# Conditioning tiles of the first feed-forward in slots of their own, and gate rows by one transpose, a row in DRAM and a load into all partitions

**Profile.** How to read it: one execution, slowest core, us unless ns; L and a number is a source line. 1 busy time by engine, 2 the same in 40 slices (tenths; PEclk the granted TensorE clock), 3 DMA queues, 4 the chain that set the end, 5 groups by cost and what they waited for, 6 DMA issues and landing times.

```text
span 1870.1 us, 23040 instructions
## 1 busy us (share of the span) xinstructions
PE 1833.5 (98%) x8864; PEld 1543.4 (83%) x8864; DVE 1338.6 (72%) x1432; ACT 895.5 (48%) x1145; POOL 149.4 (8%) x308
## 2 busy tenths in 40 slices
PE   6999999999999999999999999999999999999998
PEld 6888877887888888899989788888888888888886
DVE  5998888888888888788666768787555555544444
ACT  4688543444444344554446546444444444444443
POOL 0000012211120000000000000111111121200000
PEclk9999999999999999999999999999999999999999
DMA  9998899999999999678882575999777776655553
GB/s 375 407 395 273 284 333 320 346 341 341 337 323 342 328 325 329 234 227 259 283 278 80 188 262 153 332 305 306 231 204 202 203 208 201 206 195 192 193 194 131
DMA packets 246123, 498.65 MB, mean 267 GB/s; under 512 B 26503, under 2 KB 37117, under 8 KB 245757
## 3 DMA queue, kind: packets, MB, share of 16 engines
q1 hardware_dynamic: 235408, 486.67, 77.6%
q0 software_dynamic: 9728, 9.98, 1.7%
q10 hardware_dynamic: 876, 0.53, 0.1%
HBM read 485.04 MB, written 2.10 MB: 260 GB/s over the span
## 4 chain that ended last, share of the span: by engine, by line
PE 85%; DVE 6%; DMA 4%; DVEq 2%; ACT 2%; issue 1%; SPq 0%; ACTq 0%
PE pair L1515 25%; PE pair L1517 25%; PE pair L1516 25%; PE pair L1564 2%; PE pair L1567 2%; PE pair L1566 2%; DMA raw<-in_w_up 2%; DVE w_lo L958 1%; DMA start_raw<-in_w_ada 1%; DVE start_acc L1000 1%; PE tps L1598 1%; DVE acc L972 1%; DVEq L999 1%; ACT w_hi L589 1%; DMA raw<-in_w_down 1%
## 5 line engine op out<-in xcount | busy, mean ns | idle before, releaser
L589 ACT ACTIVATE w_hi<-raw 128x1024 fp32r<-128x1024 f32 x634 | 668.0, 1056 | 866.1 <-PE pair L1517 396.0
L958 DVE TENSOR_TENSOR w_lo<-raw,w_hi 128x1024 fp32r<-128x1024 f32 x634 | 768.3, 1216 | 409.0 <-ACT w_hi L589 406.7
L1515 PE MATMUL pair<-w_hi,h_hi 128*128 128x512 f32 (+1 forms) x1656 | 645.7, 390 | 8.0 <-DVE w_lo L958 6.6
L1517 PE MATMUL pair<-w_hi,h_lo 128*128 128x512 f32 (+1 forms) x1656 | 642.8, 388 | 0.0
L1516 PE MATMUL pair<-w_lo,h_hi 128*128 128x512 f32 (+1 forms) x1656 | 642.5, 388 | 0.0
L1515 PEld LDWEIGHTS pair<-w_hi,h_hi 128*128 128x128 f32 x1656 | 311.2, 188 | 74.8 <-DVE w_lo L958 9.1
L1517 PEld LDWEIGHTS pair<-w_hi,h_lo 128*128 128x128 f32 x1656 | 311.2, 188 | 64.0
L1516 PEld LDWEIGHTS pair<-w_lo,h_hi 128*128 128x128 f32 x1656 | 311.4, 188 | 62.5
L972 DVE SCALAR_TENSOR_TENSOR acc<-raw,c_col,acc 128x1024 f32<-128x1024 f32 x210 | 269.8, 1285 | 25.6 <-DMA raw<-in_w_ada 6.9
L1515 PE MATMUL pair<-w_hi,hid_hi 128*128 128x512 f32 x704 | 274.9, 391 | 0.5 <-DVE w_lo L958 0.5
L1517 PE MATMUL pair<-w_hi,hid_lo 128*128 128x512 f32 x704 | 274.0, 389 | 0.0
(11 more groups left out here) (215 smaller groups left out, 908.1 us busy)
## 6 DMA issues: line engine op xcount, KB each, us to landing
raw<-in_w_ada SPq DMA_DIRECT2D x224, 512.0 KB, 4.5
raw<-in_w_gate SPq DMA_DIRECT2D x176, 512.0 KB, 4.5
raw<-in_w_up SPq DMA_DIRECT2D x176, 512.0 KB, 5.0
raw<-in_w_down SPq DMA_DIRECT2D x176, 512.0 KB, 4.7
start_raw<-in_w_ada SPq DMA_DIRECT2D x64, 512.0 KB, 9.1
raw<-in_w_in SPq DMA_DIRECT2D x56, 512.0 KB, 4.5
raw<-in_w_o SPq DMA_DIRECT2D x32, 512.0 KB, 4.3
y<-y POOLq DMA_DIRECT2D x304, 32.0 KB, 3.7
```

What stands on the lines that cost most here:

```text
L589: nc.scalar.activation(w_hi[:, w % HI_RING, :, 0:n], raw[:, r % RING, :, 0:n], ACT.Copy).then_inc(hi_ready, 1)
L958: nc.vector.tensor_tensor(w_lo[:, r % RING, :, 0:n], raw[:, r % RING, :, 0:n], w_hi[:, w % HI_RING, :, 0:n], ALU.subtract).then_inc(raw_us ...
L1515: nc.tensor.matmul(o, hi, wh, start=first and kk == 0, stop=False, skip_group_check=added)
L1517: ins = nc.tensor.matmul(o, lo, wh, start=False, stop=last and kk == 1, skip_group_check=added)
```

**Old kernel.**

| what | value |
|---|---|
| median of 3 runs | 1875.02 us |
| profiled execution | 1871.93 us, its span 1870.1 us |
| TensorE matmul busy | 1833.5 us, 98% |
| VectorE busy | 1338.6 us, 72% |
| ScalarE busy | 895.5 us, 48% |
| DMA moved | 498.65 MB, mean 267 GB/s |
| `raw<-in_w_ada` loads | 224 of 512 KB |

**Reference program.**

```python
cond = silu(c)
mod = cond @ w_ada + b_ada
sh1, sc1, gt1, sh2, sc2, gt2, sh3, sc3, gt3 = split(mod, 9)
h = modulate(rmsnorm(x, g_ffn1_pre), sh1, sc1)            # h * (1 + scale) + shift
y = rmsnorm((silu(h @ w1_gate) * (h @ w1_up)) @ w1_down, g_ffn1_post)
x = x + 0.5 * gt1 * y
h = modulate(rmsnorm(x, g_mix_pre), sh2, sc2)
y = hybrid_mixer(h, ...)                                  # two attention groups, then @ w_o
x = x + gt2 * rmsnorm(y, g_mix_post)
h = modulate(rmsnorm(x, g_ffn2_pre), sh3, sc3)
y = rmsnorm((silu(h @ w2_gate) * (h @ w2_up)) @ w2_down, g_ffn2_post)
x = x + 0.5 * gt3 * y
```

**Patch.** In the first feed-forward's gate, up and down products conditioning tiles no longer take a slot of the ring. They go to eight other slots, laid over memory that is free at the time (the end of the hidden activations, half of `y`, and `h_hi` once the gate and up products are done): four slots during the gate and up products, two for the first eight weight tiles of the down projection, four after that. Weight tiles keep the ring of eight for themselves there. Everywhere else the order of slots is as before.

A gate row is made by one transpose of g_col into 16 x 128, one ScalarE copy, a store of 8 KB to DRAM and a load of that row into all 128 partitions (1 MB), both issued by GpSimd; in the feed-forwards the load waits until eight tiles before the end of the first down block. VectorE waits for that load where it waited for ScalarE's copies.

```diff
+IN_LAST = (RING, RING + 1)
+IN_GU = (RING, RING + 1, RING + 2, RING + 3)
+IN_DOWN = (RING + 4, RING + 5, RING + 6, RING + 7)
+SLOTS = 2 * RING
...
+    slots, main, gu_side, down_side = [], 0, 0, 0
+    for name, blocks in sorted(pl.items(), key=lambda v: v[1][0].r):
+        for n, b in enumerate(blocks):
+            w = 0
+            for kind, _ in b.seq:
+                w += kind == "W"
+                if kind == "W" or name not in ("gu1", "down1"):
+                    slots.append(main % RING)
+                    main += 1
+                elif name == "gu1":
+                    slots.append(IN_GU[gu_side % len(IN_GU)])
+                    gu_side += 1
+                elif n == 0 and w <= 8:
+                    slots.append(IN_LAST[down_side % len(IN_LAST)])
+                    down_side += 1
+                else:
+                    slots.append(IN_DOWN[down_side % len(IN_DOWN)])
+                    down_side += 1
...
+        gate_flat = tmp[0:KD, 0, 0:P]
+        gate_rows_of = nc.dram_tensor("gate_rows", (3, D), F32).ap()
...
+        def held_by(r):
+
+            return max((q for q in range(r) if slots[q] == slots[r]), default=None)
...
-                if r >= RING:
-                    before = r - RING
-                    if order[before] == "W":
-                        sp.wait_ge(w_used, order[:before + 1].count("W"))
-                    else:
-                        sp.wait_ge(raw_used, before + 1)
-                sp.dma_start(raw[:, r % RING, :, 0:n], src).then_inc(raw_landed[r % RING], 16)
+                before = held_by(r)
+                if before is None:
+                    if slots[r] == IN_GU[0]:
+                        sp.wait_ge(start_used, by_dve(4 * KD))
+                    if slots[r] == IN_GU[2]:
+                        sp.wait_ge(w_used, 2 * (2 * OPEN + 2) + 2)
+                    if slots[r] == IN_DOWN[0]:
+                        sp.wait_ge(w_used, pl["gu1"][-1].w_end)
+                elif order[before] == "W":
+                    sp.wait_ge(w_used, order[:before + 1].count("W"))
+                else:
+                    sp.wait_ge(raw_used, before + 1)
+                sp.dma_start(raw_tile(r)[:, :, 0:n], src).then_inc(raw_landed[slots[r]], 16)
...
+            def spread_gate(k, fill, dst, down=None):
+
+                pool.wait_ge(t_taken["a"], taken[fill][1])
+                pool.dma_start(gate_rows_of[k].rearrange("(k p) -> k p", p=P), gate_flat).then_inc(gate_stored, 16)
+                pool.wait_ge(gate_stored, 16 * (k + 1))
+                if down is not None:
+                    pool.wait_ge(w_used, down.w_end - 8)
+                pool.dma_start(dst, gate_rows_of[k:k + 1, :].to_broadcast([P, D])).then_inc(gate_landed, 16)
...
-            def gate_row(dst, t0, j0, n):
-                for j in range(n):
-                    act.wait_ge(t_full, t0 + j + 1)
-                    nc.scalar.activation(dst[:, (j0 + j) * NB:(j0 + j + 1) * NB], tps[:, (t0 + j) % 2, :],
-                                         ACT.Copy).then_inc(t_taken["a"], 1)
+            def gate_row(n):
+
+                act.wait_ge(t_full, n + 1)
+                nc.scalar.activation(gate_flat, tps[0:KD, n % 2, 0:P], ACT.Copy).then_inc(t_taken["a"], 1)
...
-                dve.wait_ge(t_taken["a"], taken[gate_fill][1])
+                dve.wait_ge(gate_landed, 16 * (GATE[branch] + 1))
...
-                for j in range(DB):
-
-                    transposes(t0 + j, [g_col[:, k:k + 1].to_broadcast([P, P]) for k in range(4 * j, 4 * j + 4)])
+                transposes(t0, [g_col[:, :]])
```

More of the change, by code:

```diff
@@ L159, in make_plan @@
             fills("open", 2 * (OPEN_FF - 1), "v")
-        fills("gate" + f, 4, "a")
+        fills("gate" + f, 1, "a")
         if f == "1":
@@ L167, in make_plan @@
             fills("pt", 2 * HEADS, "a")
-            fills("gatemix", 4, "a")
+            fills("gatemix", 1, "a")
     taken = [(o, owner[:n + 1].count(o)) for n, o in enumerate(owner)]
-    return pl, tp, taken, order
+    return pl, tp, taken, order, slots
 def build(nc, A, const, out):
-    pl, tp, taken, order = make_plan()
+    pl, tp, taken, order, slots = make_plan()
     ctx = ExitStack()
@@ L203, in build @@
         tmp = sb("tmp", [P, 2, NB])
+        with nc.sbuf_tensor("side_h", [P, len(IN_DOWN), 2, NB], F32) as side_h:
+            pass
         h_hi = sb("h_hi", [P, KD, SEQ], F32R)
@@ L237, in build @@
             part.append(start.enter_context(nc.sbuf_tensor("part1", [P, OPEN_FF, TT, NB], F32)))
+        with ExitStack() as side:
+            last = (FB - 1) * DB * SEQ
+            side.enter_context(nc.sbuf_tensor("side_gap_hi", [P, last], F32))
+            side_hi = side.enter_context(nc.sbuf_tensor("side_hi", [P, 2, NB], F32))
+            side.enter_context(nc.sbuf_tensor("side_gap_lo", [P, last], F32))
+            side_lo = side.enter_context(nc.sbuf_tensor("side_lo", [P, 2, NB], F32))
         hid_hi = sb("hid_hi", [P, FF // P, SEQ], F32R)
@@ L280, in build @@
         mps = ctx.enter_context(nc.psum_tensor("mps", [P, 2, NB], F32))
-        raw_landed = [sem(f"raw_landed{i}") for i in range(RING)]
+        raw_landed = [sem(f"raw_landed{i}") for i in range(SLOTS)]
         small_landed = sem("small_landed")
@@ L301, in build @@
         gate_ready = sem("gate_ready")
+        gate_stored = sem("gate_stored")
+        gate_landed = sem("gate_landed")
         half_used = sem("half_used")
@@ L350, in landed, with raw_tile @@
         def landed(r):
-            extra = sum(q <= r and q % RING == r % RING for q in doubled)
-            return 16 * (r // RING + 1 + extra)
+            extra = sum(q <= r and slots[q] == slots[r] for q in doubled)
+            return 16 * (slots[:r + 1].count(slots[r]) + extra)
+        side_y = y[:, 1, :].rearrange("p (s c n) -> p s c n", s=2, c=2)
+        side_tiles = [side_lo[:, :, :], side_hi[:, :, :]] + [side_y[:, k] for k in range(2)] + [side_h[:, k] for k in range(len(IN_DOWN))]
+        def raw_tile(r):
+            return raw[:, slots[r]] if slots[r] < RING else side_tiles[slots[r] - RING]
+        def held_by(r):
+            return max((q for q in range(r) if slots[q] == slots[r]), default=None)
         N_X0, N_Y1, N_X1, N_QA, N_KV, N_YM, N_XM, N_Y2 = 0, 1, 3, 4, 5, 6, 8, 9
@@ L535, in load_heads @@
                         r = b.r + u
-                        sp.wait_ge(w_used if order[r - RING] == "W" else raw_used,
-                                   order[:r - RING + 1].count("W") if order[r - RING] == "W" else r - RING + 1)
+                        before = held_by(r)
+                        sp.wait_ge(w_used if order[before] == "W" else raw_used,
+                                   order[:before + 1].count("W") if order[before] == "W" else before + 1)
                         for k in range(2):
-                            sp.dma_start(raw[:, r % RING, k, :].rearrange("p (h e) -> p h e", h=heads),
-                                         src[:, k]).then_inc(raw_landed[r % RING], 16)
+                            sp.dma_start(raw[:, slots[r], k, :].rearrange("p (h e) -> p h e", h=heads),
+                                         src[:, k]).then_inc(raw_landed[slots[r]], 16)
                 four = (slice(0, 4), slice(4, 8))
@@ L567, in _, with move @@
         def _(pool):
-            for m in range(OPEN_FF - 1, 2 * FB):
+            def move(m):
                 pool.wait_ge(s_turned, moved(m))
@@ L575, in _ @@
                                        turned_s[q * BLK:(q + 1) * BLK, b]).then_inc(hid_landed[m // FB], 16)
+            def spread_gate(k, fill, dst, down=None):
[5 more added lines that the diff above has]
+                pool.dma_start(dst, gate_rows_of[k:k + 1, :].to_broadcast([P, D])).then_inc(gate_landed, 16)
+            for m in range(OPEN_FF - 1, FB):
+                move(m)
+            spread_gate(0, tp["gate1"], gate_ffn, pl["down1"][0])
+            spread_gate(1, tp["gatemix"], gate_mix)
+            for m in range(FB, 2 * FB):
+                move(m)
+            spread_gate(2, tp["gate2"], gate_ffn, pl["down2"][0])
         @block.scalar
@@ L582, in hi_unit @@
                 r, w = b.r_of(u), b.w + u
-                act.wait_ge(raw_landed[r % RING], landed(r))
+                act.wait_ge(raw_landed[slots[r]], landed(r))
                 if w >= HI_RING:
@@ L588, in hi_unit @@
                     nc.scalar.activation(w_hi[:, w % HI_RING, :, n:n + HEADS], forget[:, 2 * u:2 * u + 2, :], ACT.Copy)
-                nc.scalar.activation(w_hi[:, w % HI_RING, :, 0:n], raw[:, r % RING, :, 0:n], ACT.Copy).then_inc(hi_ready, 1)
+                nc.scalar.activation(w_hi[:, w % HI_RING, :, 0:n], raw[:, slots[r], :, 0:n], ACT.Copy).then_inc(hi_ready, 1)
             def square_x(k, n):
@@ L819, in _ @@
                 hi_unit(b0, 1)
-                gate_row(gate_ffn, tp["gate" + f], 0, 4)
+                gate_row(tp["gate" + f])
                 k_y = N_Y1 if f == "1" else N_Y2
@@ L937, in _ @@
```

(36 more changed lines are left out.)

**Estimate beforehand.** The kernel was taken as bound by TensorE nearly everywhere; 1875 - 4 (gate and up products) - 6 (gate rows) + 1 (two slots in the down projection) = 1866 us, range 1859 to 1872.5.

**After the run.** Faster: a run takes 1.0% less time than it did.

The kernel now takes 1856.99 us (median of five runs, 1854.2 to 1857.49) against 1875.02 us before: the ratio is 0.9899, 95% interval 0.9888 to 0.991, or 18 us less by the medians. The forecast was 1866 us, in a range that ended at 1859.

A forecast was written before the change was run, and what follows sets the result against it.

The forecast's parts named there:

- the two places where time would be won: The first feed-forward's seven later column blocks, about 4 us, and the three gate rows, 6 us; TensorE isn't fed at its pace there.
- about 4 us of the 5 to 10: First feed-forward's gate and up products: conditioning tiles moved elsewhere let eight weight tiles be ahead, saving about 4 us.
- at most 10 us from the pace of the matmuls: First feed-forward's later column blocks: 1319 products in 307 us would take 297 us at the second feed-forward's pace.
- 5.4 us from TensorE's listed waits: Same blocks: TensorE waited 5.4 us for a rounded-off weight tile, behind ScalarE waiting for weight loads.
- 338 GB/s at a DMA share of 0.98: Same blocks: the bytes stay and the stretch already moves this much, against a share of 0.71 later, limiting the gain.
- VectorE's 268 busy us of 307: Same blocks: VectorE is busy 268 of 307 us, counted as a reason to expect only about 4 us.
- room for only four or five weight tiles: Same blocks: twelve of 28 tiles are conditioning tiles in the ring of eight, so only four or five weight tiles are ahead.
- The gate rows: 6 us forecast: Three gate rows: one transpose replaces sixteen transposes and a wait for ScalarE's copies, saving 6 us in all.
- The 2 us for each place: Each gate row: 2.26 us of transposes and waiting should become about 0.25 us, 2.0 us saved.
- so it hid, as forecast: Gate rows: the row through DRAM and the 1 MB load, needed only tens of us later, should hide in the feed-forwards.
- The allowance of 1 us for the two slots: Down projection's first eight weight tiles: two slots for six conditioning tiles; a waiting load holds weight loads behind it, costing 1 us.

**Why the prediction was wrong.**

The direction was right, and so were the two places where time would be won; the time was 1857.0 us, below the range of 1859 to 1872.5, because the term for the gate and up products, 4 us, was sized at less than half of the 9.5 us that it measured. In the stretches of the profiles the slots of their own (side slots) save 9.5 us in the gate and up products and 1.7 us in the down projection, and the gate rows 5.2 us on top, 16.4 us together; the forecast added up 4 + 6 - 1 = 9 us.

**The main cause.** The gate and up products of the first feed-forward became 9.5 us shorter (320.7 to 311.2 us from the end of the opening to the first gate row) because weight tiles land early enough for ScalarE and VectorE to run ahead of TensorE. With the side slots alone, and the gate rows of before, this stretch took 311.2 us and the kernel 1862.9 us; with the gate rows alone it took 321.1 us and the kernel 1869.1 us.

**The step that failed: "about 4 us of the 5 to 10" for the gate and up products.** The prediction counted at most 10 us from the pace of the matmuls and 5.4 us from TensorE's listed waits, and then took less than that, because the stretch already moved 338 GB/s at a DMA share of 0.98 and the bytes stayed. It measured 9.5 us: all that the pace had shown. The bytes didn't hold the stretch at 338 GB/s: after the change 374 GB/s were moved from 256 to 300 us at a share of 1.03, and the profile of either kernel has a slice of 407 GB/s. A DMA share near 1 stood beside 338 and beside 374 GB/s in these traces, so it said nothing on what was left. The Trainium skill ("DMA: Bandwidth & Descriptors", Specifications) has an HBM limit of about 358 GB/s per core, and says under Measured that a single core alone reached 425 with transfers of 16 MB; the 407 GB/s slice lies above the first figure, as the second would have it.

**VectorE's load was read as a limit, and it was a matter of when.** The prediction put VectorE's 268 busy us of 307 against the gain. VectorE does no less work after the change. It has bursts, 3.0 us of transposes and sums at the end of a conditioning half and the hidden block's rest, that a shortage of tiles left it no lead to absorb; with the tiles landed early the same burst stands 5.5 us sooner and costs TensorE nothing. Six weight slots gave the whole gain (311.2 us, against 316.6 with five, both with four conditioning slots), with a median of no more than 0.6 us between landing and ScalarE.

**Listed waits were a lower bound.** TensorE's seven listed waits of 5.4 us in all left out what came behind them. After the longest (1.90 us) the clock was at the lower of its two levels for a while, seven matmuls at 0.43 in place of 0.23 us and two in between (0.38 and 0.28), 1.6 us more; and the first matmul after it took 0.50 us. Counting matmuls in the window (1334 before, 1377 after, from 216 to 526 us) gives 43 x 0.2265 = 9.7 us.

**Why only four or five tiles ahead were too few.** The prediction's reason, that conditioning tiles leave room for only four or five weight tiles, was right in part. With the same eight slots divided into five for weights and three for conditioning, the stretch took 313.3 us: 7.4 us came back without more room in all. In the shared ring weight loads went behind conditioning loads and took 5.5 us to land, against 4.8 when they went first. With five weight and four conditioning slots the weight loads went first too, and it was 316.6 us, 4.1 us less than before. What is due to the order and what to five slots in place of 4.6 (the weight tiles' average share of the eight) wasn't separated, and why a fourth conditioning slot did worse isn't settled. What is shown is that five slots weren't enough and six were.

**The gate rows: 6 us forecast, 5.4 us measured** with the rows alone, by the ratio of the times (2.8 to 8.1 us); the stretches say 5.2 us once the side slots are in place. The 2 us for each place held for the second (2.3 us) and the third (2.2 us). At the first it held only for the row itself (2.41 to 0.26 us between two products). Without side slots in the down projection the stretch from there to the mixer was 1.0 us longer than before, with more waits for weight tiles; with them the new row made it only 0.7 us shorter (252.37 to 251.64 us). With the whole change VectorE never waited for the broadcast load, so it hid, as forecast.

**The allowance of 1 us for the two slots** at the start of the down projection was right in size: TensorE waited 1.18 us there. It came only with the shorter gate row; with the row of before and the same two slots there was no such wait, so it is a part of what the first row's saving lost. And the prediction put at nothing what the side slots do for the rest of the down projection: with the gate rows of before that stretch went from 254.10 to 252.37 us, and with the new ones it took 254.0 us with side slots in the gate and up products alone and 251.6 us with them in both.

**What stays open.** The start of the kernel, to the end of the opening, took 215.8 to 220.4 us in the profiles of kernels that are alike there; what varies wasn't tried. Another 2.3 us of the difference between 18 us (medians) and 15.7 us (profiles) lies in which executions were profiled.

**What to carry to other kernels.**

Count TensorE's matmuls in a stretch against its own pace elsewhere; that gave the prize of the slots here (10 us forecast as the most, 9.5 measured), while the waits, the DMA share and VectorE's busy share all argued it down. If ScalarE picks tiles up 0.02 us after they land, a burst of a later engine has no lead to draw on; asking for a weight tile one slot earlier (six slots in place of five) can remove the stall though no byte less is moved. Time saved in a stretch that is itself short of data can be lost again: of the first gate row's 2 us nothing was left in the shared ring, and 0.7 us with the data coming earlier.

**What the runs showed of the hardware that was not expected.**

A wait of TensorE of 1.90 us in the kernel before, and of 2.18 us with the gate rows alone, was followed by seven and eight matmuls 0.43 us apart (granted clock 0.89 from 305 to 320 us in both), while waits of 1.52 and 0.98 us at the same place, with five weight slots, left the clock at 1.00.

A load of 1 MB from one row of DRAM into 128 partitions, issued by GpSimd in the middle of full weight traffic, landed in 7.8 us and went along with 413 GB/s from 565 to 580 us, with TensorE busy for all of the 15 us.
